# All 128 half rows of the first block gathered within the first twelve units, and five full-row buffers for the second table build

## The chip, the cores and the metric

The kernel runs on one core of one Trainium2 chip. The metric is device time in microseconds (us) of one execution of the whole program: 1823.14 us before the change, the median of 3 runs (1822.42 to 1827.43).

## What is computed

One layer over 256 tokens of width 2048: a mixing sub-layer (Fourier mixing and a two-way state-space scan), and then a layer that looks experts up by product keys. Only the second is touched:

```python
def block(tb):                                   # 128 tokens at a time, two blocks
    q = (tb @ w_query).reshape(tbn, 8, 128)      # 8 heads
    ...                                          # two top-16 lists of 128 keys per head
    top_s, pos = lax.top_k(cand, 16)             # 16 experts of 16384 per head and token
    gate = softmax(top_s)
    u = expert_u[idx]                            # (128, 8, 16, 2048)
    v = expert_v[idx]
    act = gelu(einsum('td,thkd->thk', tb, u))
    return einsum('thk,thkd->td', gate * act, v)
```

So each of the 256 tokens needs 128 rows of expert_u and 128 rows of expert_v, 8 KB each, at places that only the data tell. All is in float32. A half row is 1024 of the 2048 values; a half row for all 128 tokens of a block is 0.524 MB, a full row for 128 tokens 1.049 MB.

## The kernel before

The two blocks of 128 tokens times 8 heads are 16 units of 16 experts each. Expert n of block 0 has the numbers 0 to 127, those of block 1 the numbers 128 to 255. `u` rows are gathered for all 256 by GpSimd's indirect DMAs (one DMA brings one row for each of the 128 tokens), and VectorE makes one dot product of each (`dot(n)`, L1401 to L1416). ScalarE turns every four dot products into coefficients (`unit`, L966).

The `v` side is split in three.

- **Left halves of block 0** (experts 0 to 127): gathered as half rows (`gather_v`, L598) into four slots (`vslot`), and added up on TensorE: ScalarE writes a 128x128 diagonal matrix with the coefficients (`diagonal(m)`, L961, six of them in turn), TensorE multiplies it with the half row (`early_rows(m)`, L1937, two matmuls). The list `V_POS` says after which `u` row half row m is gathered. `diagonal` comes 10 positions ahead of that on ScalarE, TensorE takes half row m at position `V_POS[m]` in its own order.
- **Right halves of the first twelve units** (experts 0 to 191, both blocks): not gathered. TensorE multiplies all 128x128 right halves of expert_v, read in full as 128 tiles of 0.524 MB (`tile_load`, L470, on SyncE's queue), with a table of coefficients G for each block (`all_experts`, L1983). The table of block 0 is built while the dot products run (`scatter`, L1963). The table of block 1 is built after them: VectorE and ScalarE write one-hot matrices (`second_halves_stacked`, L1431; `first_halves_stacked`, L944), TensorE multiplies them in 16 batches (`scatter_stacked`, L1972), and ScalarE moves the result out (`g_out`, L954).
- **The rest of block 1** goes through a list of 160 items, `ITEMS`: 20 full `u` rows (experts 192 to 211), then 32 pairs of half rows of `v` alternating with `u` rows, 12 more `u` rows, and 64 full `v` rows. `RING_OF` says in which of the buffers `bring` an item lands, `item_load` (L605) has GpSimd wait until that buffer is free, and VectorE works items off in their order (`item`, L1463).

Around the change the order is fixed by hand on each engine:

- GpSimd: 192 `u` rows with the half rows of `V_POS` between them, then items 0, 1 and 2, then half row 116, item 3, half row 117, item 4 and so on up to half row 127 and item 14 (L640 to L646).
- VectorE: 192 dot products; the one-hots 32 and 33; item 0; then `second_halves_stacked` behind each of the items 0 to 14, so that batch b of the table can be multiplied behind item b - 1 (L1498 to L1515).
- TensorE: a batch of the table, then a half row, twelve times; then the last four batches; then the tiles (L2014 to L2022).
- ScalarE: 16 rounds of one-hots, a diagonal as long as there are half rows left, and two moves of the table (L1008 to L1014).
- SyncE: the first tile load waits until the dot product of item 14 is done (L473), the second and third wait for batches of the table (L475, L477), the fourth for the last half row (L479).

The buffers 3 and 4 of `bring` lie where the four half-row slots lie, so the first item in each of them waits until all 128 half rows are used (L616). The first 15 items use the buffers 0, 1 and 2 in turn. From item 15 on the buffers 0, 1, 3 and 4 are used in turn, from item 88 on eight.

Of the kernel before, what the change touches and what calls it, by code (L numbers as in the profile page):

```python
# [48 lines left out]
BLK = PH * TOPK  # L49
# [7 lines left out]
TILES = 4  # L57
LAST_TILES = 4
DIAGS = 6
V_EARLY = 112  # L60
V_LATE = 116
V_POS = [20 + 110 * m // 62 if m < 62 else 130 + 57 * (m - 62) // 50 for m in range(V_EARLY)] + [187, 188, 190, 191]
V_AT = {n: [m for m in range(V_LATE) if V_POS[m] == n] for n in range(N_DENSE + 16)}
OH2_AT, OH1_AT, OUT_AT, G_AT = [{n + 7 * b // 4: b for b in range(BATCHES)} for n in (130, 133, 137, 141)]
T_AT, T_ACT, DUP_AT, T_MORE, T_MORE_ACT = 134, 130, 178, 188, 187
ROUTE_AT = {16 + 49 * (r - 2) // 4: r for r in range(2, UNITS)}
ITEMS = [("u", N_DENSE + i) for i in range(20)]
# [1 line left out]
ITEMS += [("u", N_DENSE + 20 + LEFT // 2 + i) for i in range(44 - LEFT // 2)]  # L69
ITEMS += [("full", N_DENSE + i) for i in range(4 * TOPK)]  # L70
FEW, MANY = 15, 88
RING_OF = [k % 3 if k < FEW else (0, 1, 3, 4)[(k - FEW) % 4] if k < MANY else (0, 1, 3, 4, 5, 6, 7, 8)[(k - MANY) % 8] for k in range(len(ITEMS))]
RING_BASE = [16 * U_EARLY // EARLY] * 5 + [16 * ((N_DENSE - U_EARLY + NU - 1) // NU)] * 4
ROWS = [m for kind, i in ITEMS for m in {"u": [], "pair": [i, i + 1], "full": [i]}[kind]]
GAIN_AT, CLOSE_AT, RIGHT_AT = 124, len(ITEMS) - 16, len(ITEMS) - 4
# [56 lines left out]
def ring_count(k):  # L132

    mine = [j for j in range(k + 1) if RING_OF[j] == RING_OF[k]]
    return RING_BASE[RING_OF[k]] + sum(32 if ITEMS[j][0] == "pair" else 16 for j in mine)


def build(nc, x, ctx_in, w_mod, w_in, w_fmix, w_out, w_query, k1t, k2t, expert_u, expert_v,
          cols_in, rows_in, cst_in, dft_in, iota_in, out):
    with ExitStack() as ctx:  # L140
# [355 lines left out]
        def _(pool):  # L496
# [101 lines left out]
            def gather_v(m):  # L598
                if m == 0:
                    pool.wait_ge(dram_out, 80)  # L600
                if m >= V_SLOTS:
                    pool.wait_ge(v_used, m - V_SLOTS + 1)
                gather(expert_half, vslot[m % V_SLOTS], v_in[m % V_SLOTS], m, idx_left)

            def item_load(k):  # L605

                kind, i = ITEMS[k]
                slot, arrived = bring[RING_OF[k]], bring_in[RING_OF[k]]
                before = [j for j in range(k) if RING_OF[j] == RING_OF[k]]
                if k == 0:  # L610
                    pool.wait_ge(sc_ps, UNITS)
                elif k == 1:
                    pool.wait_ge(idx_ready, UNITS)
                    pool.wait_ge(slots_ps, 3)
                elif RING_OF[k] in (3, 4) and not before:
                    pool.wait_ge(v_used, BLK)  # L616
                elif RING_OF[k] >= 5 and not before:
                    pool.wait_ge(tile_used, NKEYS // 2)
# [21 lines left out]
            for k in range(3):  # L640
                item_load(k)
            for m in range(V_LATE, BLK):
                gather_v(m)
                item_load(m - V_LATE + 3)
            for k in range(BLK - V_LATE + 3, len(ITEMS)):
                item_load(k)  # L646
# [3 lines left out]
        def _(act):  # L650
# [293 lines left out]
            def first_halves_stacked(b):  # L944

                act.wait_ge(slots_evac, 4)
                act.wait_ge(g_ps, BATCHES - 3 + b if b < 4 else BATCHES + 2 * (b - 3))
                o, t = oh1[b % 4], b * BATCH
                for i in range(BATCH):
                    ins = A(o[:, i, :], iota128, ACT.Abs, scale=-1.0, bias=eT[:, 0, t + i:t + i + 1])  # L950
                step(ins)
                A(o, o, ACT.Relu, scale=-1.0, bias=1.0).then_inc(oh_act, 1)
# [8 lines left out]
            def diagonal(m):  # L961
                if m >= DIAGS:
                    act.wait_ge(v_used, m - DIAGS + 1)
                A(diag_slot[m % DIAGS], ident, ACT.Copy, scale=coef[:, m:m + 1]).then_inc(coef_ready, 1)
# [38 lines left out]
                unit(u)  # L1003
            coef_out_stacked()
            first_halves_stacked(2)
            for m in range(V_LATE, V_LATE + 2):
                diagonal(m)
            for b in range(STACKED):  # L1008
                if b + 3 < STACKED:
                    first_halves_stacked(b + 3)  # L1010
                if V_LATE + 2 + b < BLK:
                    diagonal(V_LATE + 2 + b)
# [1067 lines left out]
```

## Time and profile before

| | before |
|---|---|
| median of 3 runs | 1823.14 us (1822.42 to 1827.43) |
| profiled execution | 1818.17 us, span 1816.1 us |
| TensorE busy | 1471.4 us (81%) |
| VectorE busy | 1306.9 us (72%) |
| GpSimd busy (issuing gathers) | 892.8 us (49%) |
| ScalarE busy | 436.8 us (24%) |
| data moved | 683.72 MB, mean 376 GB/s |
| share of the 16 DMA engines: GpSimd's queue, SyncE's queue | 68.8%, 25.7% |

The span is the time from the first to the last instruction that the profiler saw. The profiled execution takes 2.07 us more than its span. Engines are busy when an instruction runs; GpSimd's is busy while it writes the descriptors of a gather. GB/s is what all DMA engines moved in a stretch, and the clock of TensorE stands as a share of 2.4 GHz (0.50 is 1.2 GHz).

### The profile page before, as it was taken

Reading aid. Unit: us, or ns where it says so; the run is one execution under the profiler, and the core shown is the slowest. Engines: PE = TensorE matmul, PEld = TensorE weight load, DVE = VectorE, ACT = ScalarE, POOL = GpSimd, SP = SyncE. Lnnn points to the kernel's source line nnn. Section 1 sums busy time; section 2 is a strip of 40 time slices with the busy share of each in tenths; the row PEclk is TensorE's granted clock in tenths of the full one; section 3 lists DMA queues with packets and bytes.
Section 4 is the critical chain, followed back from the end, with each engine's and each line's share of the span. In section 5 each row is a group of like instructions: output and inputs, shape, how many; then the busy total and the mean of one; then the engine's idle time right before and its main releaser. Section 6 shows DMA issues by size and latency. Waiting matters only on the chain.

```text
span 1816.1 us, 13738 instructions
## 1 busy us (share of the span) xinstructions
PE 1471.4 (81%) x4549; PEld 704.4 (39%) x4549; DVE 1306.9 (72%) x1688; ACT 436.8 (24%) x1176; POOL 892.8 (49%) x666
## 2 busy tenths in 40 slices
PE   5989999999999465655655665668999999989963
PEld 3434464565459321111111332345444444433321
DVE  3128888777048999999998899888556656556678
ACT  3012211120122222121223687777000000000000
POOL 0012243212006788887777788866545554322262
PEclk9999999999999766666568899989999999999986
DMA  9999998897558999999999999989999999999997
GB/s 363 383 357 339 337 370 281 315 360 289 214 191 346 376 419 419 419 418 419 418 419 418 418 396 395 417 321 388 414 412 413 414 413 414 382 419 416 417 421 318
DMA packets 164022, 683.72 MB, mean 376 GB/s; under 512 B 16433, under 2 KB 19057, under 8 KB 120689
## 3 DMA queue, kind: packets, MB, share of 16 engines
q0 software_dynamic: 92160, 503.36, 68.8%
q1 hardware_dynamic: 71360, 176.36, 25.7%
q10 hardware_dynamic: 432, 3.15, 0.4%
q8 instruction: 36, 0.59, 0.1%
q14 instruction: 34, 0.27, 0.0%
HBM read 678.51 MB, written 4.29 MB: 376 GB/s over the span
## 4 chain that ended last, share of the span: by engine, by line
DMA 35%; PE 28%; POOL 18%; DVE 11%; issue 5%; SPq 2%; ACT 1%; DVEq 0%; POOLq 0%; ACTq 0%
DMA arena<-in_expert_v,arena 27%; POOL arena L576 18%; DMA arena<-in_expert_u,arena 7%; PE PS L1858 6%; PE PS L1700 6%; PE PS L1601 5%; DVE arena L1414 4%; PE PS L1934 2%; DVE arena L1449 2%; PE PS L1582 2%; SPq L392 1%; DVE arena L1459 1%; PE PS L1557 1%; DMA arena<-in_w_in 1%; DMA arena<-in_w_mod 1%
## 5 line engine op out<-in xcount | busy, mean ns | idle before, releaser
L1414 DVE CUSTOM_DVE_ANT_0 arena<-arena 128x2048 f32<-128x2048 f32 x256 | 578.4, 2289 | 95.6 <-DMA arena<-in_expert_u,arena 94.9
L576 POOL DMA_INDIRECT arena<-in_expert_v,arena x256 | 408.6, 1596 | 294.3 <-DVE arena L1459 108.4
L1934 PE MATMUL PS<-arena 128*128 128x512 f32 x512 | 355.1, 832 | 244.0 <-DMA arena<-in_expert_v,arena 242.9
L576 POOL DMA_INDIRECT arena<-in_expert_u,arena x256 | 386.6, 1510 | 238.2 <-DVE arena L1389 89.3
L1986 PE MATMUL PS<-arena 128*128 128x512 f32 x1024 | 454.7, 602 | 16.6 <-DMA arena<-in_expert_v 14.7
L1986 PEld LDWEIGHTS PS<-arena 128*128 128x128 f32 x1024 | 194.0, 192 | 276.7 <-issue 234.2
L1934 PEld LDWEIGHTS PS<-arena 128*128 128x128 f32 x512 | 114.6, 248 | 452.1 <-DMA arena<-in_expert_v,arena 355.9
L1121 DVE SCALAR_TENSOR_TENSOR arena<-arena 128x1024 f32<-128x1024 f32 x120 | 160.6, 1339 | 21.4 <-DMA arena<-in_w_mod 18.5
L506 POOL DMA_DIRECT2D arena<-in_w_mod x128 | 68.6, 538 | 203.5 <-DVE arena L1121 175.1
L1459 DVE SCALAR_TENSOR_TENSOR arena<-arena 128x2048 f32<-128x2048 f32 x51 | 119.9, 2351 | 66.3 <-DMA arena<-in_expert_v,arena 65.7
L972 ACT ACTIVATE arena<-arena 128x4 f32<-128x4 f32 x64 | 13.0, 202 | 585.2 <-DVE arena L1414 514.2
L1449 DVE SCALAR_TENSOR_TENSOR arena<-arena 128x1024 f32<-128x1024 f32 x63 | 80.9, 1285 | 67.4 <-DMA arena<-in_expert_v,arena 66.2
L1858 PE MATMUL PS<-arena 128*128 128x512 f32 x256 | 110.9, 593 | 0.8 <-DVE arena L1308 0.8
L1700 PE MATMUL PS<-arena 128*128 128x512 f32 x256 | 111.3, 593 | 0.0
L1601 PE MATMUL PS<-arena 128*128 128x512 f32 (+1 forms) x256 | 99.6, 547 | 1.1 <-DMA arena<-in_w_in 1.1
L1700 PEld LDWEIGHTS PS<-arena 128*128 128x128 f32 x256 | 48.5, 190 | 60.3 <-issue 60.3
L1858 PEld LDWEIGHTS PS<-arena 128*128 128x128 f32 x256 | 48.2, 190 | 60.1 <-issue 60.1
L1601 PEld LDWEIGHTS PS<-arena 128*128 128x128 f32 x256 | 48.7, 193 | 47.5 <-issue 43.9
L1089 DVE TENSOR_TENSOR arena<-PS,arena 128x8 f32<-128x8 f32 x8 | 1.3, 167 | 89.0 <-PE PS L1567 89.0
L501 POOL MEMSET arena<- 128x1 f32 x8 | 0.3, 115 | 123.5 <-PE PS L1567 123.5
L1904 PE MATMUL PS<-arena 128*128 128x128 f32 x512 | 59.7, 275 | 0.5 <-ACT arena L865 0.5
L1904 PEld LDWEIGHTS PS<-arena 128*128 128x128 f32 x512 | 59.4, 192 | 1.4 <-issue 0.7
(261 smaller groups left out, 1377.5 us busy)
## 6 DMA issues: line engine op xcount, KB each, us to landing
arena<-in_w_mod POOLq DMA_DIRECT2D x128, 512.0 KB, 6.9
arena<-in_expert_v SPq DMA_DIRECT2D x128, 512.0 KB
arena<-in_w_mod SPq DMA_DIRECT2D x32, 1024.0 KB, 14.4
arena<-in_w_in SPq DMA_DIRECT2D x28, 1024.0 KB, 14.6
arena<-in_w_out SPq DMA_DIRECT2D x16, 1024.0 KB, 12.3
arena<-in_w_query SPq DMA_DIRECT2D x8, 1024.0 KB, 8.6
arena<-in_x SPq DMA_DIRECT2D x4, 1024.0 KB, 7.5
arena<-cum_rows SPq DMA_DIRECT2D x4, 1024.0 KB, 9.3
```

What stands on the lines that cost most here:

```text
L506: nc.gpsimd.dma_start(slots[s], src).then_inc(tail_in[s], 16)
L576: nc.gpsimd.indirect_dma_start(slot, None, table, bass.IndirectOffsetOnAxis(ap=rows[:, n:n + 1], axis=0),).then_inc(arrived, 16)
L1121: ins = stt(acc, tile, s2[:, k, 0:1], acc, ALU.mult, ALU.add)
L1414: V.tensor_tensor_reduce(out=rows, in0=rows, in1=h2row[u // PH], scale=1.0, scalar=0.0, op0=ALU.mult, op1=ALU.add, accum_out=dots[:, u % B ...
L1449: ins = stt(a[:, 0:HALF], row, c, a[:, 0:HALF], ALU.mult, ALU.add)
L1459: ins = stt(a, row, c, a, ALU.mult, ALU.add)
L1601: ins = M(o, wring[j % 2][:, k, (b % 4) * P:(b % 4 + 1) * P], rhs, start=(k == 0), stop=(k == KT - 1))
L1700: ins = M(PS[:, j % 2, :], hT[:, 0, k, t * P:(t + 1) * P], wring[(R_FZ + c) % 2][:, k, :], start=(k == 0), stop=(k == KT - 1))
L1858: ins = M(PS[:, (n % 2) * 2 + t, :], cat[:, k % 8, t * P:(t + 1) * P], wring[(R_OUT + n) % 2][:, k, :], start=(start and k == ks[0]), stop ...
L1904: ins = M(PS[:, 4 + u % 2, 0:P], wring[j % 2][:, k, (h % 4) * P:(h % 4 + 1) * P], h2T[t][:, k, :], start=(k == 0), stop=(k == KT - 1))
L1934: ins = M(PS[:, b, :], diag_slot[m % DIAGS], slot[:, b * NQ:(b + 1) * NQ], start=(m == 0), stop=(m == BLK - 1))
L1986: ins = M(PS[:, 2 + 2 * blk + h, :], G[blk][:, i, :], tile[i % TILES][:, h * NQ:(h + 1) * NQ], start=(i == 0), stop=(i == NKEYS - 1 and bl ...
```

## The change

`V_POS` has a place for each of the 128 half rows: 75 at positions 20 to 128 (62 before), 49 at 130 to 185 (50 before) and four at 187, 188, 189 and 191 (187, 188, 190 and 191 before). None is left for the stretch behind the 192 `u` rows. Items 3 to 14 use the buffers 0 to 4 in turn in place of 0 to 2.

```diff
-V_EARLY = 112
-V_LATE = 116
-V_POS = [20 + 110 * m // 62 if m < 62 else 130 + 57 * (m - 62) // 50 for m in range(V_EARLY)] + [187, 188, 190, 191]
+V_LATE = BLK
+V_POS = [20 + 110 * m // 75 if m < 75 else 130 + 57 * (m - 75) // 49 if m < 124 else 187 + (m - 124) * 4 // 3 for m in range(V_LATE)]
...
-RING_OF = [k % 3 if k < FEW else (0, 1, 3, 4)[(k - FEW) % 4] if k < MANY else (0, 1, 3, 4, 5, 6, 7, 8)[(k - MANY) % 8] for k in range(len(ITEMS))]
+RING_OF = [k % 3 if k < 3 else k % 5 if k < FEW else (0, 1, 3, 4)[(k - FEW) % 4] if k < MANY else (0, 1, 3, 4, 5, 6, 7, 8)[(k - MANY) % 8] for k in range(len(ITEMS))]
...
-            for m in range(V_LATE, V_LATE + 2):
+            for m in range(V_LATE, min(V_LATE + 2, BLK)):
                 diagonal(m)
```

`FEW` is 15, `BLK` is 128. The loops over `range(V_LATE, BLK)` and the conditions `V_LATE + b < BLK` are empty or false now. Line numbers below L60 are one lower in the changed kernel.

On GpSimd, in the first stretch (positions 50 to 60 or so), a gather of a full `u` row is 128x2048 and one of a half row 128x1024. Before:

```order
L576 DMA arena<-in_expert_u,arena 128x2048 x2
L576 DMA arena<-in_expert_v,arena 128x1024
L576 DMA arena<-in_expert_u,arena 128x2048 x2
L576 DMA arena<-in_expert_v,arena 128x1024
L576 DMA arena<-in_expert_u,arena 128x2048
L576 DMA arena<-in_expert_v,arena 128x1024
```

After the change, at the same place:

```order
L575 DMA arena<-in_expert_u,arena 128x2048
L575 DMA arena<-in_expert_v,arena 128x1024
L575 DMA arena<-in_expert_u,arena 128x2048 x2
L575 DMA arena<-in_expert_v,arena 128x1024
L575 DMA arena<-in_expert_u,arena 128x2048
L575 DMA arena<-in_expert_v,arena 128x1024
```

A half row used to come behind two `u` rows mostly; now it comes behind one or two in turn.

On GpSimd again, at the end of the 192 `u` rows and in the second table build. `idx_ready` with `sc_ps` marks item 0, `slots_ps` item 1, `v_used` alone a half row or the first use of the buffers 3 and 4. Before:

```order
L576 DMA arena<-in_expert_v,arena 128x1024 [waits v_used]
L576 DMA arena<-in_expert_u,arena 128x2048 [waits idx_ready,sc_ps]
L576 DMA arena<-in_expert_u,arena 128x2048 [waits slots_ps,idx_ready]
L576 DMA arena<-in_expert_u,arena 128x2048
L576 DMA arena<-in_expert_v,arena 128x1024 [waits v_used]
L576 DMA arena<-in_expert_u,arena 128x2048 [waits u_used]
L576 DMA arena<-in_expert_v,arena 128x1024 [waits v_used]
```

After the change:

```order
L575 DMA arena<-in_expert_v,arena 128x1024 [waits v_used]
L575 DMA arena<-in_expert_u,arena 128x2048 [waits idx_ready,sc_ps]
L575 DMA arena<-in_expert_u,arena 128x2048 [waits slots_ps,idx_ready]
L575 DMA arena<-in_expert_u,arena 128x2048
L575 DMA arena<-in_expert_u,arena 128x2048 [waits v_used] x2
L575 DMA arena<-in_expert_u,arena 128x2048 [waits u_used] x11
L575 DMA arena<-in_expert_u,arena 128x2048 [waits idx_ready,u_used]
```

The twelve half rows between the items are gone. Items 3 and 4 wait for the last half row in place of a dot product; items 5 to 16 wait for the dot product five items before them.

On TensorE, from the last half row within the 192 positions into the table of block 1 (L1934 is a half row, L1969 a batch of the first table, L1958 a transposition of coefficients, L1980 a batch of the second, 8 matmuls each). Before:

```order
L1934 MATMUL PS<-arena 128x512 x2
L1969 MATMUL PS<-arena 128x128 x12
L1958 MATMUL PS<-arena 128x128
L1980 MATMUL PS<-arena 128x128 x8
L1934 MATMUL PS<-arena 128x512 x2
L1980 MATMUL PS<-arena 128x128 x8
```

After the change:

```order
L1933 MATMUL PS<-arena 128x512 x2
L1968 MATMUL PS<-arena 128x128 x12
L1957 MATMUL PS<-arena 128x128
L1979 MATMUL PS<-arena 128x128 x128
L1985 MATMUL PS<-arena 128x512 x512
```

The 16 batches stand behind each other without a half row between them, and the tiles follow at once.

## Rows read from the trace of the kernel before

**Rows 1.** The page, 40 equal slices of 45.4 us: DMA share in tenths, GB/s.
```profile
DMA  9999998897558999999999999989999999999997
GB/s 363 383 357 339 337 370 281 315 360 289 214 191 346 376 419 419 419 418 419 418 419 418 418 396 395 417 321 388 414 412 413 414 413 414 382 419 416 417 421 318
```

**Rows 2.** Stretches from the first half rows to the end; columns as in their heading.
```profile
core 0: us, PE busy (x) PEld busy (x) DVE busy (x) ACT busy (x) POOL busy (x), PEclk, DMA share, GB/s
640.00:1000.00 360.00, 211.11 (x263) 66.60 (x263) 332.28 (x547) 83.60 (x257) 290.07 (x177) 0.67 1.02 419
1000.00:1200.00 200.00, 131.02 (x436) 68.05 (x437) 177.92 (x283) 145.57 (x423) 163.85 (x99) 0.93 1.01 408
1200.00:1225.00 25.00, 17.56 (x89) 11.27 (x88) 19.91 (x39) 22.01 (x63) 13.10 (x8) 0.80 0.68 242
1225.00:1270.00 45.00, 40.51 (x228) 25.09 (x228) 37.53 (x64) 32.91 (x82) 29.24 (x20) 0.92 1.00 386
1270.00:1540.00 270.00, 268.86 (x620) 118.97 (x621) 161.08 (x133) 11.53 (x55) 144.10 (x99) 0.99 1.02 414
1540.00:1560.00 20.00, 20.00 (x47) 8.77 (x47) 10.31 (x10) 2.12 (x10) 3.77 (x4) 1.00 0.88 333
1560.00:1800.00 240.00, 198.64 (x403) 76.72 (x401) 155.52 (x88) 9.24 (x28) 85.09 (x69) 0.93 1.02 419
```

**Rows 3.** Waits of VectorE, 640 to 1000 us: total, times, longest.
```profile
DVE arena L1414 <- DMA arena<-in_expert_u,arena: 17.0, 22, 1.8
```

**Rows 4.** Waits of VectorE, 1000 to 1205 us.
```profile
DVE arena L1428 <- PE PS L1969: 15.5, 9, 2.5
DVE arena L1414 <- DMA arena<-in_expert_u,arena: 0.2, 1, 0.2
```

**Rows 5.** Timeline of GpSimd: start, us, engine, line, operation, idle before and releaser.
```profile
1186.89 1.91 POOL L576 DMA_INDIRECT arena<-in_expert_v,arena  x1 [0.30 <-PE PS L1934]
...
1194.52 2.37 POOL L576 DMA_INDIRECT arena<-in_expert_v,arena  x1 [0.30 <-issue]
1207.91 0.94 POOL L576 DMA_INDIRECT arena<-in_expert_u,arena  x1 [11.02 <-DVE arena L1414]
```

**Rows 6.** Three stretches of 5 us, columns as in rows 2.
```profile
1200.00:1205.00 5.00, 1.57 (x12) 1.21 (x11) 1.38 (x4) 4.84 (x19) 0.00 (x0) 1.00 0.66 270
1205.00:1210.00 5.00, 1.48 (x7) 1.22 (x8) 5.00 (x12) 4.88 (x16) 1.78 (x2) 0.54 0.16 29
1210.00:1215.00 5.00, 5.00 (x17) 2.93 (x16) 5.00 (x7) 4.81 (x13) 2.58 (x3) 0.50 0.89 324
```

**Rows 7.** Timeline of VectorE: one-hots and dot products of the items 0, 1, 2, 10, 14.
```profile
1204.14 1.29 DVE L1428 TENSOR_TENSOR arena<-arena 128x512 f32<-128x512 f32 x2 [3.62 <-ACT arena L915]
1205.35 2.29 DVE L1414 CUSTOM_DVE_ANT_0 arena<-arena 128x2048 f32<-128x2048 f32 x1
...
1209.65 2.28 DVE L1414 CUSTOM_DVE_ANT_0 arena<-arena 128x2048 f32<-128x2048 f32 x1
...
1212.90 2.28 DVE L1414 CUSTOM_DVE_ANT_0 arena<-arena 128x2048 f32<-128x2048 f32 x1
...
1216.13 2.28 DVE L1414 CUSTOM_DVE_ANT_0 arena<-arena 128x2048 f32<-128x2048 f32 x1
...
1246.00 2.29 DVE L1414 CUSTOM_DVE_ANT_0 arena<-arena 128x2048 f32<-128x2048 f32 x1 [0.42 <-DMA arena<-in_expert_u,arena]
...
1260.92 2.29 DVE L1414 CUSTOM_DVE_ANT_0 arena<-arena 128x2048 f32<-128x2048 f32 x1 [0.17 <-DMA arena<-in_expert_u,arena]
```

**Rows 8.** Timeline of TensorE around the second table build.
```profile
1196.67 1.98 PE L1934 MATMUL PS<-arena 128*128 128x512 f32 x4 [0.89 <-DMA arena<-in_expert_v,arena]
...
1208.99 3.06 PE L1980 MATMUL PS<-arena 64*128 64x128 f32 x16 [2.90 <-DVE arena L1438]
...
1215.69 1.71 PE L1980 MATMUL PS<-arena 64*128 64x128 f32 x16
...
1271.14 19.08 PE L1986 MATMUL PS<-arena 128*128 128x512 f32 x37 [2.90 <-DMA arena<-in_expert_v]
```

**Rows 9.** Timeline of SyncE's queue: the first tile load.
```profile
1263.25 45.78 SPq L483 DMA_DIRECT2D arena<-in_expert_v  x14
```

**Rows 10.** Timeline of ScalarE: moves of the table in one round, table of block 1.
```profile
1244.24 1.15 ACT L959 ACTIVATE arena<-PS 128x512 f32<-128x512 f32 x2 [0.28 <-PE PS L1980]
```

## The prediction

> **What bounds the kernel now.** I read the slices of the page first, then the stretches behind the mixing layer, then the waits of VectorE, and last the order of single instructions around 1200 us. In the slices the reader is to see a plateau: from slice 15 on the DMA engines are full, at 412 to 421 GB/s, with dips at slices 24 and 25, at 27 and 28, and at 35 [rows 1]. The stretches say the same: 419 GB/s at a share of 1.02 between 640 and 1000 us, and again from 1560 to 1800 us [rows 2]. I take 419 GB/s as full. A half row for 128 tokens (0.524 MB) is then 1.25 us of the DMA engines, a full row (1.049 MB) 2.50 us. The bytes are the same before and after. So the end of the kernel moves only by what changes in the time that the DMA engines stand idle, and the sum is a sum of lost DMA time.
>
> TensorE is busy 268.86 of 270 us between 1270 and 1540 us, but the DMA engines are full at the same time, and from 1560 us on TensorE is busy 198.64 of 240 us only [rows 2]: it starves there for data. The tiles are no bound of their own at the end.
>
> Lost DMA time of before, each as length times (1 - GB/s / 419) [rows 2]: 1000 to 1200 us, at 408 GB/s, 5.3 us; 1200 to 1225 us, at 242, 10.6 us; 1225 to 1270 us, at 386, 3.5 us; 1270 to 1540 us 3.2 us; 1540 to 1560 us 4.1 us. The change touches the first three. I call the middle two the table build: 14.1 us lost.
>
> **First part: twelve half rows earlier.** 13 more stand at positions 20 to 128, one fewer from 130 on. The first stretch has full DMA engines, and VectorE waits for the `u` rows there (17.0 us in 22 waits) [rows 2, 3]. So nothing hides them: 13 x 1.25 = 16.3 us later at the end of it. VectorE, GpSimd (290 of 360 us busy) and TensorE (211 of 360) have room for them. The positions 130 to 191 are another case: VectorE waits 0.2 us for data and 15.5 us for TensorE's batches, and the DMA engines lose 5.3 us [rows 2, 4]. One half row less either shortens the stretch by 1.25 us or becomes 1.25 us of idle DMA time. Bounds: the loss grows by 1.25 us, or, if the later start lets the queue stay full, the 5.3 us go. VectorE, the busiest there at 178 of 200 us, speaks for the upper one, the batches that wait behind half rows for the middle. I take +0.6 us. By the same count the last half row of the 192 positions arrives 12 x 1.25 = 15.0 us later, plus that 0.6.
>
> **Second part: the table build without half rows.** I count from the last half row on TensorE, 1196.67 us in before [rows 8], and leave the shift of 15 us away. Before: the last item ahead of a wait was queued by 1194.52 + 2.37 us, GpSimd then idled 11.02 us for the dot product of item 0, and the rate fell to 270, 29 and 324 GB/s in 5 us each [rows 5, 6]. That hole goes in part. Items 3 and 4 now wait for the last half row, which TensorE has done 1.98 us after its start [rows 8], so five full rows (12.5 us) follow the last half row without a gap.
>
> Then VectorE is late. Its one-hots wait for ScalarE, and item 0 starts at 1205.35 us, 8.7 us behind the half row; item 1 starts at 1209.65, and items 1 to 3 follow each other every (1216.13 - 1209.65) / 2 = 3.24 us where no data are waited for [rows 7]: a dot product and four small one-hots. Nothing shortens that. Where before has half rows between, the pace is set by the DMA engines: 2.50 + 1.25 = 3.75 us, from item 10 to item 14 (1260.92 - 1246.00) / 4 = 3.73 us [rows 7]. Item 14 therefore ends at 13.0 + 13 x 3.24 + 2.3 = 57.4 us, where in before it ended, and released the first tile load, at 1263.25 - 1196.67 = 66.6 us [rows 9]. The build is 9.2 us shorter, against 15.6 us that the start is later: the tiles start about 6 us later.
>
> But that is not the end of the kernel. From the fifth item on a full row of 2.50 us is asked for every 3.24 us, and 0.74 us of each step is idle. An item is released by the dot product five before it, until item 15; items 17 and 18 wait for 13 and 14. How long from the release to the first byte: before, dot product 0 ends at 1205.35 + 2.29 = 1207.64, item 3 is issued at 1207.91, and 5 x (0.029 + 0.324) = 1.77 MB are through by 1215 us [rows 5 to 7]. That is 4.2 us of full rate, so the data start at 1210.8, 3.2 us behind the release. Item 17 is released at 54.2 us, its data run from 57.4 us; then item 18 and the first tiles are asked for at once, and the queue is full. Until 57.4 us exactly the rows of items 0 to 16 have come, 17 x 2.50 = 42.6 us. Lost: 14.8 us, in place of 14.1. When the tile loads start, before has moved 66.6 - 14.1 = 52.5 us of data, 15 full rows beside the 12 half rows (15.0 us); after has moved 17. These two rows pay back 5 of the 6 us.
>
> The Trainium skill, DMA: Bandwidth & Descriptors, section on the anatomy of one DMA by GpSimd's path, gives about 2.0 us fixed and the bytes at 436 GB/s, so 4.4 us for a full row. The rows above give 3.2 + 2.5 = 5.7 us from the release on, and they decide. By the page the build would lose about 13.5 us and the sum be about 1.3 us less.
>
> The five buffers alone I cost at nothing beyond the start: with three, an item released by the end of the dot product three before it would be there 5.7 us later, and is needed 3 x 3.24 - 2.29 = 7.4 us later.
>
> Dropped on TensorE and ScalarE: 12 half rows of 1.98 us and 12 diagonals in this stretch, made up earlier. A batch takes 1.71 us at full clock and 3.06 us at half clock [rows 8], both under 3.24 us.
>
> **Sum.** +0.6 (positions 130 on) + 0.7 (table build) = +1.3 us. The profiled execution (1818.17 us, span 1816.1) would go to a span of 1817.4 us and 1819.5 us in all; it lies 5.0 us under the median of the runs, to which the same difference is added: 1823.1 + 1.3 = 1824.4 us. Bounds: VectorE's wait of 3.62 us ahead of item 0 [rows 7] might go and the loss of 5.3 us too, 1.3 - 3.6 - 5.9 = -8.2 us; upward the batches may set the pace, below, and the other bound of the first part adds 0.6 us.
>
> **Rivals.**
> - *The batches are slow, slower than before.* Without half rows TensorE has 1.71 us of work in each 3.24 us. In the first stretch, busy 59% of the time, its mean clock is 0.67, and right at the start of the build it is 0.54 and 0.50 [rows 2, 6]. If the whole build runs at half clock and each batch also has to wait for a move out of its bank (1.15 us for two [rows 10]), the step is 3.06 + 0.6 = 3.7 us: 13 x 0.42 = 5.5 us more, +6.8 us, 1830 us. It decides from the point at which batch and wait exceed 3.24 us and VectorE's five one-hot buffers are full. Against it: two banks alternate, and a batch at half clock fits without the wait. The Trainium skill, TensorE: Matmul & The Clock Gate, part on the clock gate, says that the throttled clock is the default and that activity lifts it; by that rule this build, with less work, is a place where it falls. Chance 0.15.
> - *The start of the tiles sets the end.* TensorE is full from 1271 to 1540 us; if the tiles are the bound after all, the end moves with their start, 6 us, to 1829 us. Against it the starving from 1560 us on. Chance 0.15.
> - *The loss from 1000 to 1200 us is used up.* The later queue is fuller and part of the 5.3 us and of VectorE's 3.6 us goes: about -5.5 us, 1817.5 us. For it: in before the DMA engines are 11 GB/s short there. Against it: VectorE's own work does not shrink. Chance 0.20.
> - *The change doesn't do what it says.* The order shows that it does; only the wait of items 3 and 4 is left. If they came late, VectorE would not feel it, as item 3 is needed 19 us behind the last half row. No chance of its own.
>
> **How the numbers follow.** The forecast has 0.50, and lies within 0.3%. 0.3% (5.5 us) is about what a measurement can tell from no change; that is 1817.7 to 1828.6 us. Of the first two rivals' 0.30 some 0.22 lies beyond it, of the third's 0.20 some 0.14; a little of the forecast's goes to either side. Slower 0.23, same 0.61, faster 0.16. The range takes in the rivals' middles: 1816.5 to 1830.5 us.
>
> **What would show it.** In the profile after: 419 GB/s kept up to 1000 us and dot product 191 ending 15 to 16 us later; the half-row matmuls gone between the batches; dot products of the items 1 to 14 every 3.2 us with no wait for data; DMA at some 320 GB/s (1.049 MB in 3.24 us) in the build, without the hole of 29 GB/s; the first tile load about 6 us later; a full DMA share right after, and items further ahead. It would be wrong if the batches are more than 3.3 us apart, if the DMA engines are less than full behind the build, or if dot product 191 ends under 12 or over 18 us later.

## The result: slower by 0.38%

| | before | after |
|---|---|---|
| median of 13 runs | 1823.31 us | 1829.74 us (1822.54 to 1838.64) |
| ratio of after to before | | 1.0038 (95%: 1.0023 to 1.0052), +6.9 us (+4.2 to +9.5) |
| profiled execution, span | 1818.17 us, 1816.1 us | 1825.96 us, 1824.0 us |
| last dot product of the first twelve units ends | 1200.4 us | 1215.1 us |
| item 0 starts | 1205.35 us | 1222.36 us |
| first tile load | 1263.25 us | 1271.19 us |

The loss is real and small. The DMA part of the page after, against [rows 1]:

```profile
DMA  9999998897558999999999999988999999999997
GB/s 363 381 358 340 345 353 286 316 355 295 207 198 340 383 418 419 418 419 418 419 419 418 417 395 419 417 349 295 413 413 413 414 413 415 374 419 417 417 421 309
```

The reader is to see two slices: 321 and 388 GB/s before have become 349 and 295 (slices 27 and 28). The dip is wider, not gone. The stretches after, with the columns of [rows 2]:

```profile
640.00:1000.00 360.00, 220.02 (x289) 70.92 (x290) 319.88 (x532) 78.25 (x241) 285.20 (x181) 0.73 1.02 418
1000.00:1200.00 200.00, 126.39 (x410) 62.86 (x409) 179.24 (x285) 147.90 (x428) 165.20 (x103) 0.95 1.01 413
...
1215.00:1240.00 25.00, 18.43 (x101) 17.13 (x100) 19.04 (x39) 21.86 (x62) 6.56 (x7) 0.57 0.73 258
1240.00:1280.00 40.00, 37.66 (x190) 33.52 (x189) 38.84 (x66) 31.40 (x83) 18.73 (x12) 0.50 0.85 298
1280.00:1540.00 260.00, 260.00 (x606) 115.04 (x605) 154.30 (x127) 9.03 (x43) 138.55 (x96) 1.00 1.02 413
```

VectorE was busy 332.28 us in the first of these stretches before and is busy 319.88 us now: it gets less done because the DMA engines, as full as before, also carry the extra half rows. From 1240 to 1280 us it is busy 38.84 of 40 us while the DMA engines give 298 GB/s. That pair of numbers is the table build in short (from here on, "the build"): VectorE is the bound, and the DMA engines are not asked for more.

The same stretch measured from one event to another, from the last half row on TensorE to the first tile load. Of before:

```profile
1196.67:1263.25 66.58, 56.86 (x289) 34.72 (x290) 55.17 (x97) 50.82 (x132) 39.91 (x27) 0.87 0.88 335
```

Of after:

```profile
1212.00:1271.19 59.19, 51.15 (x265) 46.56 (x266) 53.23 (x97) 47.31 (x122) 19.65 (x15) 0.53 0.81 282
```

It is 7.4 us shorter. With 419 GB/s taken as full, 66.58 x (1 - 335/419) = 13.3 us of DMA time were lost in it before and 59.19 x (1 - 282/419) = 19.4 us are lost now. The hole of [rows 6] is still there, later and in two parts:

```profile
1216.00:1217.00 1.00, 1.00 (x11) 1.00 (x10) 0.00 (x0) 0.41 (x1) 0.69 (x2) 0.98 0.24 98
...
1224.00:1225.00 1.00, 0.00 (x0) 0.00 (x0) 1.00 (x4) 0.97 (x5) 0.08 (x1) 0.50 0.00 0
```

The first part stands between the data of item 2 and those of item 3, which is asked for only when TensorE has used the last half row; the second stands ahead of item 5, which waits for the dot product of item 0. Taken over 5 us they are shallower than the 29 GB/s of before: 252, 244 and 210 GB/s from 1215 to 1230 us.

VectorE after, items 0 to 3 and 14, in place of [rows 7]:

```profile
1221.14 1.29 DVE L1427 TENSOR_TENSOR arena<-arena 128x512 f32<-128x512 f32 x2 [5.96 <-ACT arena L914]
1222.36 2.28 DVE L1413 CUSTOM_DVE_ANT_0 arena<-arena 128x2048 f32<-128x2048 f32 x1
...
1226.65 2.28 DVE L1413 CUSTOM_DVE_ANT_0 arena<-arena 128x2048 f32<-128x2048 f32 x1
...
1229.90 2.28 DVE L1413 CUSTOM_DVE_ANT_0 arena<-arena 128x2048 f32<-128x2048 f32 x1
...
1233.15 2.28 DVE L1413 CUSTOM_DVE_ANT_0 arena<-arena 128x2048 f32<-128x2048 f32 x1
...
1268.88 2.28 DVE L1413 CUSTOM_DVE_ANT_0 arena<-arena 128x2048 f32<-128x2048 f32 x1
```

From item 1 to item 14 no row names a wait: (1268.88 - 1226.65) / 13 = 3.25 us each, as forecast. The wait ahead of item 0 is 5.96 us in this execution, 3.62 in that of before. Where it comes from is seen on TensorE and ScalarE, after:

```profile
1212.00 3.20 PE L1933 MATMUL PS<-arena 128*128 128x512 f32 x4 [3.32 <-DMA arena<-in_expert_v,arena]
1214.99 2.46 PE L1968 MATMUL PS<-arena 128*128 128x128 f32 x16
```

```profile
1216.59 0.60 ACT L958 ACTIVATE arena<-PS 128x512 f32<-128x512 f32 x1 [7.28 <-PE PS L1968]
1217.08 1.27 ACT L936 ACTIVATE arena<-arena 128x128 f32<-128x128 f32 x4
```

The last half row stands ahead of the batches 29 and 30 in TensorE's order. TensorE waits 3.32 us for its data, ScalarE waits 7.28 us for batch 29, writes the one-hots of batch 31 only then, and VectorE waits for ScalarE. So the arrival of one half row holds three engines. How long varies from one execution to the next: with the positions of before this wait was 3.62, 4.28 and 5.68 us (before, "before, four half rows first" and "twelve half rows left out"), with those of the changed kernel 3.80, 3.99, 5.82 and 5.96 us ("after, less on VectorE", "new positions alone", "after, matmuls added" and after). The growth between the two executions shown is therefore not shown to come from the change.

### The profile page after: what moved, and what is told of

It is laid out like the page before. It is cut to its first block, busy times and chain, and to the rows that moved or that the text cites. A ratio compares the mean times of both kernels' runs of the same rounds, so it can differ in the third digit from the quotient of the medians.

```text
span 1824.0 us, 13738 instructions
## 1 busy us (share of the span) xinstructions
PE 1483.3 (81%) x4549; PEld 721.2 (40%) x4549; DVE 1306.3 (72%) x1688; ACT 438.5 (24%) x1176; POOL 872.2 (48%) x666
## 4 chain that ended last, share of the span: by engine, by line
PE 44%; DMA 23%; POOL 19%; DVE 7%; issue 5%; SPq 2%; ACT 1%; DVEq 0%; POOLq 0%; ACTq 0%
DMA arena<-in_expert_v,arena 21%; POOL arena L575 19%; PE PS L1985 16%; PE PS L1699 6%; PE PS L1857 6%; PE PS L1600 5%; DVE arena L1413 3%; PE PS L1933 2%; PE PS L1581 2%; SPq L391 1%; DVE arena L1437 1%; PE PS L1556 1%; DVE arena L1458 1%; DMA arena<-in_w_mod 1%; DMA arena<-in_w_in 1%
## 5 line engine op out<-in xcount | busy, mean ns | idle before, releaser
L1933 PE MATMUL PS<-arena 128*128 128x512 f32 x512 | 343.5, 807 | 239.8 <-DMA arena<-in_expert_v,arena 231.8
L575 POOL DMA_INDIRECT arena<-in_expert_v,arena x256 | 386.9, 1511 | 309.8 <-DVE arena L1458 103.7
L1985 PE MATMUL PS<-arena 128*128 128x512 f32 x1024 | 453.8, 600 | 14.5 <-DMA arena<-in_expert_v 12.0
L1699 PE MATMUL PS<-arena 128*128 128x512 f32 x256 | 111.8, 595 | 0.0
L1857 PE MATMUL PS<-arena 128*128 128x512 f32 x256 | 110.9, 593 | 0.8 <-DVE arena L1307 0.8
L1857 PEld LDWEIGHTS PS<-arena 128*128 128x128 f32 x256 | 48.2, 190 | 60.1 <-issue 60.1
L963 ACT ACTIVATE arena<-arena 128x128 f32<-128x128 f32 x128 | 46.0, 394 | 85.8 <-PE PS L1933 84.7
```

What stands on the lines that cost most here:

```text
L575: nc.gpsimd.indirect_dma_start(slot, None, table, bass.IndirectOffsetOnAxis(ap=rows[:, n:n + 1], axis=0),).then_inc(arrived, 16)
L1699: ins = M(PS[:, j % 2, :], hT[:, 0, k, t * P:(t + 1) * P], wring[(R_FZ + c) % 2][:, k, :], start=(k == 0), stop=(k == KT - 1))
L1857: ins = M(PS[:, (n % 2) * 2 + t, :], cat[:, k % 8, t * P:(t + 1) * P], wring[(R_OUT + n) % 2][:, k, :], start=(start and k == ks[0]), stop ...
L1933: ins = M(PS[:, b, :], diag_slot[m % DIAGS], slot[:, b * NQ:(b + 1) * NQ], start=(m == 0), stop=(m == BLK - 1))
L1985: ins = M(PS[:, 2 + 2 * blk + h, :], G[blk][:, i, :], tile[i % TILES][:, h * NQ:(h + 1) * NQ], start=(i == 0), stop=(i == NKEYS - 1 and bl ...
```

## The experiments

Each was measured beside the kernel before. "Against before" is worked out from the ratio of the two. The executions of one version spread over 8 to 19 us (six executions of the new positions alone over 4.5 us), so these differences have intervals of some 3 us to either side.

The other three columns are of the profiled execution, one for each version. "First part" is the time from the first half row on TensorE to the end of dot product 191, "build" from there to the end of item 14, and "to the end" from the first half row on TensorE to the end of the span, less the same time of before. The first half row starts between 616.8 and 631.5 us in these executions, although no version changes anything ahead of it. Counted from there on, every version lies within 2.1 us of its measured difference, also where the profiled execution as a whole was an outlier (1833.51 us of "before, four half rows first" and 1829.14 us of "after, new order on TensorE").

| version | against before, us | 95%, % | first part, us | build, us | to the end, us |
|---|---|---|---|---|---|
| before |  |  | 582.7 | 62.8 |  |
| after | +6.9 | +0.23 to +0.52 | 596.8 | 56.1 | +7.3 |
| new positions alone | +9.8 | +0.35 to +0.74 | 598.8 | 55.4 | +8.0 |
| twelve half rows left out | -8.4 | -0.63 to -0.29 | 580.9 | 55.9 | -8.4 |
| after, matmuls added | +5.5 | +0.11 to +0.49 | 596.9 | 56.0 | +5.8 |
| eight half rows late | +4.2 | +0.06 to +0.40 | 587.5 | 61.4 | +5.7 |
| after, less on VectorE | -2.0 | -0.27 to +0.05 | 598.2 | 42.3 | -4.1 |
| before, four half rows first | +1.3 | -0.11 to +0.26 | 581.9 | 62.9 | +1.6 |
| the same, new order on TensorE | -2.6 | -0.31 to +0.03 | 583.6 | 58.1 | -0.8 |
| after, new order on TensorE | -2.6 | -0.28 to +0.01 | 595.9 | 50.1 | -1.9 |
| four late, two early tiles | +2.4 | -0.03 to +0.28 | 591.6 | 58.5 | +2.4 |
| four late | +5.3 | +0.06 to +0.51 | 592.7 | 60.1 | +6.5 |
| none late, two early tiles | -1.5 | -0.27 to +0.10 | 596.3 | 51.6 | 0.0 |
| four late, two early tiles, mended | -3.8 | -0.41 to 0.00 | 592.3 | 51.5 | -5.2 |

The first part shows the cost of the change by itself: 580.9 to 583.6 us with 116 half rows in it (four executions), 587.5 with 120, 591.6 to 592.7 with 124 and 595.9 to 598.8 with 128 (six executions). The means of 116 and 128 lie 14.9 us apart, 1.24 us for each half row.

**The new positions alone (three buffers).**

```diff
-RING_OF = [k % 3 if k < 3 else k % 5 if k < FEW else ...
+RING_OF = [k % 3 if k < FEW else ...
```

> The new positions alone: all 128 half rows within the first twelve units, items 3 to 14 in three buffers as before. Theory (VectorE paces the table build at 3.24 us an item, and the DMA engines idle in it because nothing else may be asked for): three or five buffers make no difference beyond the start, so as the changed kernel, +5 to +9 us against before, items still 3.25 us apart. Rival (the five buffers are what matters, they hide or cost something): more than 3 us away from the changed kernel's +6.9 us.

Measured +9.8 us, and the build 55.4 us against 56.1 us. The intervals of the two versions overlap, and the items stand 3.25 us apart in both (item 1 at 1229.64, item 2 at 1232.89 us here), up to item 13. Item 14 waited 1.24 us for its row with three buffers and for nothing with five:

```profile
1273.18 2.29 DVE L1413 CUSTOM_DVE_ANT_0 arena<-arena 128x2048 f32<-128x2048 f32 x1 [1.24 <-DMA arena<-in_expert_u,arena]
```

The build is no longer for it only because the wait ahead of item 0 was 3.99 us here and 5.96 us in the changed kernel. With three buffers and the twelve half rows left out no item waited. So the five buffers hid at most 1.3 us, in one execution, and the other part of the 2.9 us between the two ratios is not explained: to the end the two lie 0.7 us apart.

**The twelve half rows left out.**

```diff
             for m in range(V_LATE, BLK):
-                gather_v(m)
                 item_load(m - V_LATE + 3)
...
-                    pool.wait_ge(v_used, BLK)
+                    pool.wait_ge(v_used, V_LATE)
```

> The kernel before with the half rows 116 to 127 left out altogether (not gathered, no diagonal, no matmul; the sum of block 0 lacks them), so that only the build's side of the change is seen. Theory: the build gives back only what it asked of the DMA engines less the idle time that it leaves, 15.0 - 7 = 8 us, so -8 us (-6 to -10) against before, and the changed kernel lies some 15 us above this one, the price of twelve half rows at 1.25 us in the first part. Rival, the sum of the prediction (idle time grows by 0.7 us only): -14 us here. Rival two (the first part costs more than its bytes): -8 us or less here but over 17 us between this and the changed kernel.

Measured -8.4 us, and the changed kernel lies 15.3 us above. Both as the first theory had it. This splits the change into its two sides: twelve half rows earlier cost 15.3 us (15.0 by their bytes), and taking them out of the build gives 8.4 us back. The prediction had 14.3 us for that side. The profiled executions say the same: from the end of dot product 191 to the end of the span it is 609.0 us here and 608.9 us in the changed kernel, 615.7 us in before.

**TensorE kept busy.** Two matmuls of 128x512 behind each of twelve batches, into a free bank.

```diff
             for b in range(STACKED):
                 scatter_stacked(b)
-                if V_LATE + b < BLK:
-                    early_rows(V_LATE + b)
+                if b < 12:
+                    for _ in range(2):
+                        M(PS[:, 4, :], ident, cst[:, 0:4, :].rearrange("p m n -> p (m n)"), start=True, stop=True)
```

> The changed kernel with two extra matmuls of 128x512 behind each of the first 12 batches of the second table, into a free bank, as the half rows were before, but with no data fetched. Theory: TensorE's clock rises to about 1.0 in the build, but VectorE goes on at 3.24 us an item and the first tile load is at the same place; less than 1.5 us gained against the changed kernel. Rival (the half clock of TensorE makes the build slow): 3 us or more gained, items less than 3.25 us apart or the tiles starting over 3 us sooner.

The granted clock of TensorE was 0.50 from 1220 to 1280 us in the changed kernel, half of 2.4 GHz, while it worked on batches of 3.06 us (two in 5.88 us) with short gaps. With the added matmuls batches took 1.71 us from the second on:

```profile
1227.46 3.07 PE L1979 MATMUL PS<-arena 64*128 64x128 f32 x16 [2.91 <-DVE arena L1437]
1230.46 3.58 PE L2017 MATMUL PS<-arena 128*128 128x512 f32 x4
1233.97 1.71 PE L1979 MATMUL PS<-arena 64*128 64x128 f32 x16
...
1281.17 19.13 PE L1985 MATMUL PS<-arena 128*128 128x512 f32 x40 [0.69 <-ACT arena L958]
```

The build stayed at 56.0 us, the items at 3.25 us, and the time at +5.5 us, within the noise of +6.9. The half clock does not set the pace. The last row shows more: TensorE starts the tiles at 1281.17 us in place of 1276.27, 4.9 us later, and the span is the same (1823.9 and 1824.0 us). This alone is weak, since the spans scatter by more than that and the changed kernel went through its first tiles at 0.51 of the clock (1276 to 1281 us). The version with less on VectorE, below, shows it better.

**Eight half rows late.** 120 in the first part.

```diff
-V_EARLY = 112
-V_LATE = 116
-V_POS = [20 + 110 * m // 62 if m < 62 else 130 + 57 * (m - 62) // 50 for m in range(V_EARLY)] + [187, 188, 190, 191]
+V_EARLY = 116
+V_LATE = 120
+V_POS = [20 + 110 * m // 66 if m < 66 else 130 + 57 * (m - 66) // 50 for m in range(V_EARLY)] + [187, 188, 190, 191]
```

> The kernel before with four of its twelve late half rows moved into the first part (positions 20 to 128 hold 66), eight left between the items 2 to 10, three buffers. Theory (VectorE's 3.24 us leave room for 0.6 half rows an item; half rows above that pace cost nothing in the build's idle time): the four moved away cost their 5.0 us in front and give back 3 to 5 us, so 0 to +2 us against before. Rival (each moved half row costs the same share): a third of +6.9, +2.3 us.

Measured +4.2 us, between +1.1 and +7.3. That is above the theory and does not exclude the rival. The build was 61.4 us: it had shortened by 1.4 us only for 5 us of half rows; VectorE waited 4.98 us for ScalarE ahead of item 0 and 2.12 us for the row of item 5. The order of the two theories is not settled by this run.

**Less work on VectorE.** One of four one-hots per batch, so the table of block 1 is not the right one.

```diff
-                for i in range(BATCH):
+                for i in range(1):
                     ins = ts(oh2[b % 5][:, i, :], ...
```

> The changed kernel with one of the four small one-hots of each batch on VectorE in place of four (the table of block 1 then has old values in it). Theory (VectorE's 3.25 us an item is what keeps the DMA engines idle in the build): items about 2.6 us apart, 13 x 0.65 = 8.5 us of idle DMA time gone, so 7 to 9 us less than the changed kernel, -2 to 0 us against before; TensorE at half clock needs 3.06 us a batch and may hold it nearer to 3.1 through the five one-hot buffers once they are full, then 3 to 5 us less. Rival (the idle time comes from the latency of each gather or from TensorE): less than 2 us gained.

Measured 8.9 us less than the changed kernel (-2.0 us against before). The rows of VectorE:

```profile
1230.22 2.28 DVE L1413 CUSTOM_DVE_ANT_0 arena<-arena 128x2048 f32<-128x2048 f32 x1
...
1232.43 0.34 DVE L1437 TENSOR_SCALAR arena<-arena 128x128 f32<-128x128 f32 x1
1232.69 2.28 DVE L1413 CUSTOM_DVE_ANT_0 arena<-arena 128x2048 f32<-128x2048 f32 x1
```

2.47 us an item at first, and 413 to 415 GB/s between 1235 and 1250 us. Taking VectorE's work away filled the DMA engines. By the rates of the build 8.2 us of DMA time are lost in it, 19.4 us in the changed kernel. This is the direct evidence that VectorE's 3.25 us an item are what leaves them idle. TensorE's half clock (0.50 from 1235 to 1262 us) did not stand in the way.

This version also parts two explanations, the start of the tiles and the bytes that are left. TensorE came to its first tile hardly sooner than in the changed kernel:

```profile
1268.13 8.71 PE L1979 MATMUL PS<-arena 64*128 64x128 f32 x48 [0.26 <-ACT arena L958]
1277.53 22.96 PE L1985 MATMUL PS<-arena 128*128 128x512 f32 x49 [0.69 <-ACT arena L958]
```

Counted from the first half row that is 655.8 us, 2.2 us sooner than the 658.0 us of the changed kernel, but the end came 11.4 us sooner. So the start of the tiles on TensorE does not set the end.

**Before, four half rows gathered first.**

```diff
-            for m in range(V_LATE, BLK):
+            for m in range(V_LATE, V_LATE + 4):
                 gather_v(m)
-                item_load(m - V_LATE + 3)
-            for k in range(BLK - V_LATE + 3, len(ITEMS)):
+            for k in range(3, len(ITEMS)):
                 item_load(k)
+                if k >= 4 and V_LATE + k < BLK:
+                    gather_v(V_LATE + k)
```

> The kernel before with the half rows 116 to 119 gathered at once behind item 2, then items 3 and 4, then the other eight half rows one behind each of the items 4 to 11; nothing else. Theory (only idle DMA time counts): three half rows, 3.8 us, fall into the hole in front of item 3, and the rest of the build asks for 2.50 + 1.25 us on fewer steps: -2 to -4 us against before. Rival (the hole in front of item 3 is not what ends the build, since VectorE's pace sets it): within 1 us of before.

Measured +1.3 us, -2.0 to +4.7: no gain shown, where 2 to 4 us had been forecast. The hole in front of item 3 moved rather than closed (159 GB/s from 1220 to 1225 us).

**The same with a new order on TensorE**, and **the changed kernel with it**: the last two half rows ahead of the 192nd position are taken two to four positions later, behind the batches 29 and 30.

```diff
+PE_POS = V_POS[:-2] + [192, 194]
+PE_AT = {n: [m for m in range(V_LATE) if PE_POS[m] == n] for n in range(N_DENSE + 16)}
...
-                for m in V_AT[n]:
+                for m in PE_AT[n]:
                     early_rows(m)
```

> The kernel of the run before this, and TensorE takes the half rows 114 and 115 behind batches 29 and 30 of the first table in place of ahead of 28 and 29 (gathered at the same place as before). VectorE's wait of 3.6 us ahead of item 0 (5.96 us in the changed kernel) is a wait for ScalarE, which waits for these batches, which wait for the half rows to land. Theory: that wait shrinks to under 1 us and every item comes up to 3.6 us sooner; 2 to 3.6 us less than the run before this, -5 to -7 us against before. Rival (the wait is ScalarE's own work): no difference to the run before this.

> The changed kernel with the same order on TensorE for its last two half rows, 126 and 127. Theory: VectorE's wait of 5.96 us ahead of item 0 shrinks by 3 us or more, and with it the idle DMA time: 3 to 5 us less than the changed kernel, +2 to +4 against before. Rival: no difference, since items 3 and 4 then wait longer for the last half row.

Measured -2.6 us each. That is 9.5 us less than the changed kernel, more than the 3 to 5 us forecast, and 3.9 us less than "before, four half rows first", about as forecast (2 to 3.6; the -5 to -7 us against before had counted on a gain of that version that did not come). The build of the changed kernel went from 56.1 to 50.1 us, and VectorE's wait is gone. The row, which carried 5.96 us of idle time, has none:

```profile
1226.56 1.29 DVE L1429 TENSOR_TENSOR arena<-arena 128x512 f32<-128x512 f32 x2
```

6.0 of the 9.5 us are seen in the build. From the first half row to the end the two profiled executions differ by 9.2 us: 0.9 in the first part, 6.0 in the build and 2.3 behind it (the stretch from the first tile load to the end varied from 549.3 to 555.9 us over all versions, so these 2.3 us can be scatter). What the new order takes away is a wait that before has as well: the place of the last half rows in TensorE's order is a cost of its own, beside that of the moved half rows.

**Four half rows late and two early tiles; four late alone; none late and two early tiles.** All three have the new order on TensorE. The other edits of the first (the second lacks the tiles, the third the four late half rows):

```diff
-V_LATE = 116
+V_LATE = 124
...
-RING_OF = [k % 3 if k < FEW else ...
+RING_OF = [k if k < 3 else (0, 1, 3, 4)[(k - 3) % 4] if k < MANY else ...
...
-        tile = [at(k, HALF) for k in (172, 191, 195, 178)]
+        tile = [at(k, HALF) for k in (170, 174, 191, 195, 178)]
...
-                    sp.wait_ge(u_used, ITEMS[FEW - 1][1] + 1)
+                    sp.wait_ge(u_used, ITEMS[2][1] + 1)
```

> A kernel made of what the runs so far point to: 124 half rows in the first part, the last four gathered at once behind item 2 (data for the hole in front of item 3); the last two of the 124 taken by TensorE behind the batches 29 and 30; items from 3 on in the buffers 0, 1, 3, 4, so that buffer 2 is free behind item 2, and the first two tiles (of five buffers now) loaded into it then. Theory (idle DMA time in the build is all that counts, and VectorE needs some 50 us for it): against the changed kernel with the same order on TensorE (-0.14% against before), 5.0 us less in the first part, 2.5 us of tiles into idle time: -7 us or so; -6 to -10 us against before. Rival (small fillers disturb VectorE's rows as in the version with eight): -2 to -4 us against before.

> The same without the two early tiles (four tile buffers, the first tile load behind item 14 as before). Theory: 2.5 us more than the run before this. Rival (the tiles in the build get in the way of the rows that VectorE waits for): equal or less.

> All 128 half rows in the first part (the changed kernel), the order of TensorE as in the first run of these, buffers 0, 1, 3, 4 from item 3 on and two early tiles. Theory: 2.5 us less than the same without tiles (-0.14% against before), so -4 to -6 us against before, and 3 to 5 us more than the first run of these.

Two of these missed by far: +2.4 and +5.3 us in place of -7 and -4. The stretches of the second of them show why:

```profile
1225.00:1230.00 5.00, 5.00 (x35) 3.44 (x35) 3.44 (x7) 3.79 (x10) 0.00 (x0) 1.00 0.00 0
1230.00:1235.00 5.00, 4.78 (x34) 3.26 (x34) 0.00 (x0) 4.40 (x11) 1.88 (x2) 1.00 0.16 29
```

The DMA engines stood still. GpSimd, and then VectorE, of the same kernel:

```profile
1217.95 0.94 POOL L578 DMA_INDIRECT arena<-in_expert_u,arena  x1 [3.36 <-DVE arena L1415]
1232.65 0.94 POOL L578 DMA_INDIRECT arena<-in_expert_u,arena  x1 [13.77 <-PE PS L1935]
```

```profile
1238.47 2.29 DVE L1415 CUSTOM_DVE_ANT_0 arena<-arena 128x2048 f32<-128x2048 f32 x1 [10.03 <-DMA arena<-in_expert_u,arena]
```

Item 5 was put into buffer 3, which lies on the half-row slots and waits for the last half row; that one was behind three batches and three half rows on TensorE, until 1232.4 us. The early tiles helped in the profile (VectorE's longest wait was 6.26 us in place of 10.03, the build 58.5 us in place of 60.1), and the ratios differ by 2.9 us, about the 2.5 forecast, the medians by 1.8 us. The third, without late half rows, gave -1.5 us where -4 to -6 had been forecast, with an interval that takes in both -2.6 and zero: whether early tiles help there is open. One item in it waited 1.57 us for its row behind the tiles.

**Mended**: items 3 to 8 in the buffers 0, 1, 2; item 9 the first in buffer 3; two tiles loaded behind item 8.

```diff
-RING_OF = [k if k < 3 else (0, 1, 3, 4)[(k - 3) % 4] if k < MANY else ...
+RING_OF = [k % 3 if k < 9 else (0, 1, 3, 4)[(k - 7) % 4] if k < MANY else ...
...
-                    sp.wait_ge(u_used, ITEMS[2][1] + 1)
+                    sp.wait_ge(u_used, ITEMS[8][1] + 1)
```

> The version with four late half rows and two early tiles, mended: items 3 to 8 stay in the buffers 0, 1 and 2, so that the first item in buffer 3, which waits for the last half row, is item 9 in place of item 5; the two early tiles are loaded behind item 8. Theory (the 13.8 us that GpSimd stood for the last half row, and VectorE's 10.0 us wait after it, are all that made those versions slow): no DMA stretch at 0 GB/s, no wait of VectorE over 2 us in the build, 5 us less than the changed kernel with the new order on TensorE: -5 to -8 us against before. Rival (half rows between the items cost more in the build than 1.25 us each in the first part): -2 us or more.

Measured -3.8 us (ratio 0.9979, 0.9959 to 1.0000), median 1818.21 against 1823.09 us; -5 to -8 had been forecast. The wait for the last half row was indeed what broke the versions before it: the longest wait that a row of VectorE names from item 0 to item 14 is 0.81 us, the build 51.5 us. It is the fastest version here that computes everything, 10.7 us under the changed kernel. Against before its interval ends at no difference, so that it beats before is likely and not shown.

## Why the prediction was right in its range and short in its sum

The forecast was +1.3 us, and measured was +6.9. The range, 1816.5 to 1830.5 us, held the 1829.74 us; the size was off by more than four times. That the range held is luck: the forecast's own band, 1817.7 to 1828.6 us, did not reach so far, and the range did only because it was drawn out to the middles of rivals that the runs then spoke against. Two of its signs of being right failed: the hole did not go but came in two shallower parts, and the DMA engines were not full right behind the build, which the prediction itself had named as a sign of being wrong. Step by step:

- **Twelve half rows earlier: right.** No engine hid them. Left out, they give 15.3 us, against 15.0 by bytes. In the profiled executions the way from the first half row to the end of dot product 191 grew by 14.1 us (617.7 to 1200.4 us before, 618.3 to 1215.1 us after), and by 14.9 us between the means of the four executions with 116 half rows in it and the six with 128. The +0.6 us for the positions from 130 on is too small to be seen: from 1000 us to dot product 191 the rate was 407 to 410 GB/s with 116 and 404 to 413 with 128.
- **VectorE's pace in the build: right.** 3.25 us an item, 3.24 forecast, no wait for data. Three buffers were costed as good as five; in the one execution with them item 14 waited 1.24 us. The version with fewer one-hots shows this pace to be the cause of the idle time.
- **The table build's idle time, the step that failed.** The prediction counted 17 full rows between TensorE's last half row and the first tile load, and 14.8 us of idle time. The stretch shows 59.19 us at 282 GB/s, 16.7 MB, 15.9 rows, and 19.4 us idle. Two things are in this, a miscount and a later item 0. The count began at the moment when TensorE takes the half row, but parts of the items 0 to 2 were through by then; that is 17 - 15.9 = 1.1 rows, 2.8 us. The five rows did not follow the last half row without a gap, as the 98 GB/s at 1216 us show. For before the stretch was taken from the rate, not from a count, so the difference of the two did not cancel it. And item 0 started 10.4 us behind the half row and not 8.7, with a wait of VectorE of 5.96 and not 3.62 us: TensorE met its last half row and the batches behind it at a lower clock (3.20 us in place of 1.98 for the half row, 2.46 in place of 1.95 us for two batches). Since this wait varies as much between executions of the same positions, 1.7 us of the miss may be chance; the bounds looked only at the wait becoming shorter.
- **"These two rows pay back 5 of the 6 us": wrong with it.** Before had moved 66.58 us at 335 GB/s, 22.3 MB, 15.3 rows beside the half rows; after 15.9. That pays back 1.5 us. The first tile load is 7.9 us later, and so is the end: from there to the end are 552.9 us before and 552.8 us after. So even the 1.5 us are not seen at the end.
- **Right behind the build the queue was not full at once.** In the 10 us behind the first tile load the rate was 345 GB/s, a loss of 1.8 us, and 389 GB/s in before, a loss of 0.7 us. From 1270 to 1280 us it was 306 and 331 GB/s, since an item is still asked for every 3.25 us, the second tile had only been released a little before, and the third and fourth waited for the last batch.
- **The rivals.** "The start of the tiles sets the end" had the right size (1829 us) for a reason that the runs speak against: with less on VectorE the tiles started 2.2 us sooner and the end came 11.4 us sooner, and with the added matmuls they started 4.9 us later and the span was the same. What moves the end is how many bytes are left when the DMA engines are full again. "The batches are slow": the clock did fall, to 0.50 from 1220 to 1280 us, but the price set on it did not come, as batches of 3.06 us still fitted into 3.25 us. The Trainium skill, TensorE: Matmul & The Clock Gate, in the part on the clock gate, has the throttled clock as the default and activity as what lifts it; the trace agrees that the clock fell, and it rose with the added matmuls, but TensorE was busy 37.66 of 40 us at 0.50, so its busy share here does not tell when it is lifted. Only the share in the longer wait ahead of item 0 may be laid to the clock, and that was not tried alone. "The loss from 1000 to 1200 us is used up" did not show: the rates of 404 to 413 GB/s above do not part the two sets of positions.

Open remains what sets the length of the wait ahead of item 0 from one execution to the next, and how much of the miss it is.

## What to carry to other kernels

A transfer costs less than its full price in a stretch where another engine sets the pace (here 8.4 us for 15 us of half rows), and its full price in a stretch that the DMA engines bound (15 us). So ask of each transfer not whether it can be earlier, but whether the place it comes from will then be idle. When idle time is the sum, take it for both kernels in the same way, as length times missing rate between the same two events, never as a count of transfers on one side. And look at what stands behind a transfer in each engine's own order: two half rows taken behind two batches on TensorE took 9.5 us off the changed kernel, while moving twelve gathers across the kernel had added 6.9. Last, where executions scatter, look for the stretch that the change can't touch: here it was everything ahead of the first half row, and one profiled execution counted from there agreed within 2.1 us with what some twelve executions gave.

## What the runs showed of the hardware

TensorE at 0.50 of its clock was seen through a stretch in which it was busy 37.66 of 40 us, with gaps of 0.2 to 0.4 us between batches of 3.06 us, matmuls of 64 rows by 128 columns each. With two matmuls of 128x512 between them it went to 1.00 behind the second batch and stayed there.

The busy share of the DMA engines made them look fuller than they were: from 1240 to 1280 us, with a gather asked for every 3.25 us, it was 0.85 at 298 GB/s, where full means 1.02 at 419. That is 83% of the full share at 71% of the full rate, so the rate tells the room that is left better.

GpSimd issued these gathers in 0.94 us while each waited for a dot product, and in 2.5 to 2.9 us at 1256 to 1262 us, behind 3.56 us for which the profile names no releaser. With five buffers VectorE waited for none of it; with three, item 14 waited 1.24 us.
